# The second token group's first v stage moved into the first work item of a two-layer decoder trunk

## The chip, the cores and the metric

The kernel runs on the 8 cores of one Trainium2 chip. Each core takes one of the 8 prompt sequences (2048 tokens) and 16 of the 128 sample tokens. Nothing passes between the cores. The metric is the device time of the slowest core in microseconds; before the change the median of 3 runs is 446.84 us (446.76 to 447.45).

## What is computed

Two layers with the same shape, then a final RMSNorm. Cut from the reference:

```
h = rmsnorm(x, norm_g)
proj = einsum('btd,de->bte', h, w_in)          # 1024 -> 2560: a_in | a_gate | u | v | b_gate, 512 each
a_out = pool_mix(past + a_in) * silu(a_gate)   # trailing means over 2/4/8/16 tokens minus the token,
                                               # a 128x128 map for each of 4 groups, a channel scale
vn = rmsnorm(v per head of 128) * v_norm_g
b_out = u * (tril(W_s) @ vn + b) * silu(b_gate)   # chunks of 128 tokens, 4 heads
y = x + concat(a_out, b_out) @ w_out           # 1024 -> 1024
```

Outputs are the normalised rows of the prompt and the sample tokens, the last 15 a_in rows (the pooling buffers) and the vn rows of the last chunk, for each layer. Matmuls take bf16 operands; the accumulation, the norms and the residual are float32.

## The kernel before

A core's 16 token tiles (128 tokens each) form four groups G = 0 to 3 of four tiles. The work is a list of eight items (group, layer): (0,0), (1,0), (0,1), (1,1), then the same for groups 2 and 3. `run_item` (L944) writes out one item; n is its number. The rows of 8 tiles lie in `xg`. The order on every engine is the order in which the program emits operations (`S.emit`, L74); each engine runs its list in that order, and waits are put in where an operation reads or overwrites what another made. The PSUM has six banks `pF` for projections, taken in turn (`bankF.alloc`), and two `pT` for transposes; a bank can be taken again when its last reader is done.

An item has these stages on TensorE: v (`proj_tm` at C_V, 32 matmuls of 128x512, one token tile at a time), a_in (32), a_gate (32), b_gate (32) with the four pooling maps `pool_mm` between, then u (32) with the small bias and chunk matmuls, then the output projection `out_mm` (64). At the side, for each tile of v: ScalarE squares it (L633), VectorE sums it by head (L636), GpSimd takes the power -1/2 (L455, L456), and VectorE scales it into `vn_sb` (L648), from the PSUM bank. `pooling` (L583) makes the trailing means of the a_in groups: groups 0 and 1 on GpSimd, the tail of group 1 and groups 2 and 3 on VectorE; VectorE then multiplies the pooled maps into `mix` (L1030). VectorE also adds the output tiles to `xg` (L1107).

At the start of item 0 the rows come from memory, the norm of a tile is `norm_first` (ScalarE square L437 and root, VectorE reciprocal and scaling into one of three `hb` buffers, L474), `norm_tr` transposes a tile on TensorE (L514) and VectorE multiplies it by the gain into `hT` (L518). `idle_mm` issues matmuls whose result nobody reads. The rows of item 1 are normalised and transposed the same way during the output projection of item 0; later items use DMA transposes (`norm_dt`, L526).

All weights are stored as float32 and are cast to bf16 by the DMAs that GpSimd issues, in the program's order: rows x1 to x3, the v block of w_in in four pieces, the gains of v, a_in (two pieces), a_gate, b_gate, the pooling maps, u, then the first half of w_out, x4, x5, the second half, x6, x7, and small tables. x0 comes over SyncE's queue. `prep_bias` (six small VectorE operations, L397 to L404) stands in item 0 between the v matmuls. `load_second` (L932) issues the five w_in blocks of layer 1 and its pooling maps in item 0; these have their own space `win[1]`, which nobody else uses before.

Of the kernel before, what the change touches and what calls it, by code (L numbers as in the profile page):

```python
# [159 lines left out]
def build_program():  # L160
# [32 lines left out]
    with ExitStack() as es:  # L193
# [113 lines left out]

        def load_tile(t, deps=(), eng=SP):
# [11 lines left out]
        PIECES = {(0, C_V): 4, (0, C_AIN): 2}  # L320
# [147 lines left out]
        def norm_first(i):  # L468

            xa = xap(0, i)  # L470
            sq = len(S.all)
            c, rb = rstd_ops(xa, [xbuf(0, i)], D, no_pool=True)
            if i < 3:
                S.emit(DVE, lambda h: h.tensor_scalar(out=hb[:, i % NHB, :], in0=xa, scalar1=rsx[:, c:c + 1], scalar2=None,  # L474
                                                      op0=ALU.mult),
                       reads=[xbuf(0, i), rb], writes=[buf(f"hb{i % NHB}")])
            else:
                S.emit(ACT, lambda h: h.activation(out=hb[:, i % NHB, :], in_=xa, func=AF.Copy, scale=rsx[:, c:c + 1]),
                       reads=[xbuf(0, i), rb], writes=[buf(f"hb{i % NHB}")])
            return S.all[sq]  # L480
# [26 lines left out]
        def norm_tr(G, l, i):  # L507
            j = i % NHB
# [156 lines left out]


# [277 lines left out]
        def run_item(n):  # L944
# [6 lines left out]
            nrm = Norm(nx[0]) if nx is not None else None  # L951
# [6 lines left out]
            banks = [None] * TPG  # L958
            last = HALVES
            if n == 0:  # L960
                def v_part(tiles, *pieces):
                    for j in pieces:
                        for i in tiles:
                            banks[i] = proj_tm(l, i, C_V, banks[i], ((2 * j, 2 * j + 2),))
# [12 lines left out]
                v_part((2,), 0, 1)  # L977
                v_part((0, 1, 2), 2)
                v_part((3,), 0, 1, 2)
                at("pre")  # L980
                last = ((6, 8),)
            pend = None
            for i in range(TPG):
                pf, pfb = proj_tm(l, i, C_V, banks[i], last)
                st2 = v_tile(G, l, i, pf, pfb)
                if pend is not None:
                    pend()
                elif prev is not None:
# [4 lines left out]

            banks = [None] * 4
            last = HALVES
            if n == 0:
                idle_mm(4)
                banks = [proj_fm(l, C_AIN + g * 128, parts=((0, 4),)) for g in range(4)]
                last = ((4, 8),)
            for g in range(4):  # L1000
                pf, pfb = proj_fm(l, C_AIN + g * 128, banks[g], last)
                S.emit(ACT, lambda h, pf=pf, g=g: h.copy(out=a_sb[:, g % 2, HALO:AW], in_=pf[:, 0:GT]),  # L1002
                       reads=[pfb], writes=[buf(f"a_sb{g % 2}")])
                pooling(G, l, g)
            at("a")
            for g in range(4):
                pf, pfb = proj_fm(l, C_AGATE + g * 128)
                S.emit(ACT, lambda h, pf=pf, g=g: h.activation(out=mix[:, g, :], in_=pf[:, 0:GT], func=AF.Silu),
                       reads=[pfb], writes=[buf(f"mix{g}")])
                if nrm is not None and n > 0:  # L1010
                    nrm.square(g)
            if nrm is not None and n > 0:
                nrm.rstd()
# [21 lines left out]
            for hh in range(4):  # L1035
                pf, pfb = proj_fm(l, C_BGATE + hh * 128)
# [4 lines left out]
            if nrm is not None and n > 0:  # L1041
# [3 lines left out]
            def u_mm(hh):  # L1045
                pf, pfb = proj_fm(l, C_U + hh * 128)
# [83 lines left out]
            if n == 0:  # L1130
                nrm.square(0)
                nrm.square(1)
                nrm.rstd(0, 2)
                nrm.scale(0)
                nrm.scale(1)
                out_two((0, 0), (1, 0))
                out_mm(2, 0)
                out_mm(3, 0)
                nrm.square(2)
                nrm.rstd(2, 1)  # L1140
                nrm.scale(2)
                nrm.square(3)
                nrm.rstd(3, 1)
                out_mm(0, 1)
                norm_tr(*nx, 0)
                nrm.scale(3)
                norm_tr(*nx, 1)
                out_mm(1, 1)
                out_mm(2, 1)
                norm_tr(*nx, 2)  # L1150
                out_mm(3, 1)
                norm_tr(*nx, 3)
# [146 lines left out]
```

How the kernel before makes its waits and increments, by code:

```python
    def run_engine(self, e, h, sems):  # L135
        waited = {}
        for op in self.ops[e]:
            for d in op.deps:
                key, val = d.tok
                if waited.get(key, 0) < val:
                    h.wait_ge(sems[key], val)
                    waited[key] = val
            ins = op.fn(h)
            if op.dma is not None:
                ins.then_inc(sems[op.dma], 16)
            elif op.used:
                ins.then_inc(sems[e], 1)
# [1076 lines left out]
def run_sync(S, h, sems):  # L1224
    waited = {}
    ops = S.ops[SP]
    for n, op in enumerate(ops):
        for d in op.deps:
            key, val = d.tok
            if waited.get(key, 0) < val:
                h.wait_ge(sems[key], val)
                waited[key] = val
        if n == len(ops) - 1:
            break
        ins = op.fn(h)
        if op.dma is not None:
            ins.then_inc(sems[op.dma], 16)
```

## Time and profile before

The profiled execution, core 3, the slowest:

| | |
|---|---|
| span from the first to the last instruction | 445.5 us |
| spans of the 8 cores | 442.1 to 445.5 us |
| runs: median of 3 (lowest, highest) | 446.84 us (446.76, 447.45) |
| TensorE matmul busy | 424.4 us, 95% |
| VectorE / ScalarE / GpSimd busy | 297.7 / 176.6 / 154.7 us |
| mean granted TensorE clock, core 3 | 0.997 |

The execution's span stands 1.3 us under the median of the runs; the runs' time has a little more around the span. A line of the busy slices or of the timeline gives start and duration in us of the merged instructions of one kind; "[0.93 <-DMA ...]" is the idle time of that engine just before, and what ended it. In the DMA views "to landing" is the time from the issue to the end of the transfer. A matmul record runs some 0.17 us into the next one, since matmuls are pipelined.

### The profile page before, as it was taken

Reading aid. Unit: us, or ns where it says so; the run is one execution under the profiler, and the core shown is the slowest. Engines: PE = TensorE matmul, PEld = TensorE weight load, DVE = VectorE, ACT = ScalarE, POOL = GpSimd, SP = SyncE. Lnnn points to the kernel's source line nnn. Section 1 sums busy time; section 2 is a strip of 40 time slices with the busy share of each in tenths; the row PEclk is TensorE's granted clock in tenths of the full one; section 3 lists DMA queues with packets and bytes.
Section 4 is the critical chain, followed back from the end, with each engine's and each line's share of the span. In section 5 each row is a group of like instructions: output and inputs, shape, how many; then the busy total and the mean of one; then the engine's idle time right before and its main releaser. Section 6 shows DMA issues by size and latency. Waiting matters only on the chain.

```text
span 445.5 us, 7755 instructions; the slowest of 8 cores (442.1 to 445.5 us)
## 1 busy us (share of the span) xinstructions
PE 424.4 (95%) x2335; PEld 195.6 (44%) x2335; DVE 297.7 (67%) x637; ACT 176.6 (40%) x298; POOL 154.7 (35%) x250
## 2 busy tenths in 40 slices
PE   2888999999999999999999999999999999999993
PEld 1433445444444444444444444444444444444442
DVE  1766646676985687966587666777657655877654
ACT  2434144374123834348233761137312561343235
POOL 8454001710035453751047282082003410462042
PEclk9999999999999999999999999999999999999998
DMA  6999999991709915730548005000060004330013
GB/s 199 177 172 167 213 244 221 177 164 24 99 7 160 160 28 128 224 109 2 60 126 285 8 9 97 1 30 3 3 96 1 2 0 59 89 137 28 1 48 141
DMA packets 36120, 43.43 MB, mean 97 GB/s; under 512 B 27448, under 2 KB 28112, under 8 KB 34512
## 3 DMA queue, kind: packets, MB, share of 16 engines
q0 software_dynamic: 4288, 20.45, 24.3%
q1 hardware_dynamic: 5296, 14.88, 10.8%
q10 hardware_dynamic: 26496, 7.62, 9.8%
q8 instruction: 19, 0.31, 0.3%
q14 instruction: 21, 0.17, 0.1%
HBM read 42.19 MB, written 10.09 MB: 117 GB/s over the span
## 4 chain that ended last, share of the span: by engine, by line
PE 88%; DMA 6%; POOL 2%; issue 1%; DVE 1%; ACT 1%; POOLq 0%; another core or an unknown queue 0%; ACTq 0%; DVEq 0%
PE pF L547 59%; PE pF L1098 23%; DMA win<-win_h 6%; PE pF L1065 2%; PE pF L1027 2%; PE pT L577 1%; POOL win L324 1%; PE pF L577 1%; PE pF L1056 1%; POOL hT L871 1%; PE pT L514 0%; POOL xg L311 0%; POOLq L1202 0%; ACT hT L887 0%
## 5 line engine op out<-in xcount | busy, mean ns | idle before, releaser
L547 PE MATMUL pF<-hT,win 128*128 128x512 bf16 x1024 | 231.3, 379 | 2.8 <-DMA win<-win_h 1.9
L547 PEld LDWEIGHTS pF<-hT,win 128*128 128x128 bf16 x1024 | 98.6, 98 | 118.8 <-issue 5.5
L1098 PE MATMUL pF<-wout,mix 128*128 128x512 bf16 (+1 forms) x520 | 112.5, 376 | 1.1 <-DMA wout<-wout_h 0.9
L1098 PEld LDWEIGHTS pF<-wout,mix 128*128 128x128 bf16 x520 | 50.4, 98 | 60.7 <-issue 2.6
L1107 DVE TENSOR_TENSOR xg<-pF,xg 128x512 f32<-128x512 f32 (+1 forms) x65 | 43.3, 679 | 33.5 <-PE pF L1098 33.1
L455 POOL TENSOR_SCALAR ssx<-ssx 128x1 f32<-128x1 f32 (+3 forms) x24 | 14.6, 607 | 135.7 <-ACT vscr L492 127.7
L547 PE MATMUL pF<-win,hT 128*128 128x512 bf16 x256 | 56.9, 379 | 0.1
L492 ACT ACTIVATE vscr<-xg 128x1024 bf16<-128x1024 f32 x40 | 42.2, 1056 | 33.5 <-DVE xg L1107 20.4
L504 ACT ACTIVATE hb<-xg,ssx 128x1024 bf16<-128x1024 f32 x28 | 30.7, 1141 | 58.8 <-POOL smpb L777 19.4
L633 ACT ACTIVATE vscr<-pF 128x512 f32<-128x512 f32 x32 | 19.1, 597 | 69.3 <-PE pF L547 56.4
L455 POOL TENSOR_SCALAR ss<-ss 128x4 f32<-128x4 f32 (+1 forms) x34 | 9.5, 281 | 94.6 <-DVE ss L636 94.0
L1030 DVE SCALAR_TENSOR_TENSOR mix<-pF,cpk,mix 128x512 bf16<-128x512 f32 x32 | 23.5, 748 | 24.9 <-PE pF L1027 24.9
L1002 ACT COPY a_sb<-pF 128x512 f32<-128x512 f32 x32 | 18.5, 586 | 51.2 <-DVE a_sb L590 25.1
L456 POOL TENSOR_TENSOR ss<-ss,nhalf 128x4 f32<-128x4 f32 (+1 forms) x34 | 36.1, 1061 | 5.0
L547 PEld LDWEIGHTS pF<-win,hT 128*128 128x128 bf16 x256 | 24.7, 98 | 29.8 <-issue 1.0
L648 DVE SCALAR_TENSOR_TENSOR vn_sb<-pF,ss,vg_bc 128x128 bf16<-128x128 f32 x120 | 33.7, 344 | 5.9 <-POOL ss L456 5.6
L1047 DVE TENSOR_TENSOR mix<-pF,mix 128x512 bf16<-128x512 f32 x32 | 22.1, 692 | 15.5 <-PE pF L547 15.1
L610 DVE TENSOR_TENSOR Tt<-Tt 128x512 f32<-128x512 f32 (+3 forms) x40 | 27.9, 697 | 4.2
L636 DVE TENSOR_REDUCE ss<-vscr 128x4 f32<-128x512 f32 x32 | 21.8, 681 | 12.6 <-ACT vscr L633 12.6
L1037 ACT ACTIVATE mix<-pF 128x512 bf16<-128x512 f32 x32 | 18.6, 596 | 25.5 <-PE pF L547 25.4
L619 DVE SCALAR_TENSOR_TENSOR d_sb<-hb,a_sb 128x512 bf16<-128x512 f32 x8 | 5.5, 693 | 26.1 <-POOL halo L617 26.1
L1069 DVE TENSOR_TENSOR mix<-pF,mix 128x512 bf16<-128x512 f32 x32 | 21.2, 685 | 1.0
(113 smaller groups left out, 335.9 us busy)
## 6 DMA issues: line engine op xcount, KB each, us to landing
win<-win_h POOLq DMA_DIRECT2D x8, 1024.0 KB, 48.2
y<-xg SPq DMA_DIRECT2D x12, 512.0 KB, 3.0
xg<-x SPq DMA_DIRECT2D x9, 512.0 KB, 5.1
wout<-wout_h POOLq DMA_DIRECT2D x4, 1024.0 KB, 33.8
xg<-x POOLq DMA_DIRECT2D x7, 512.0 KB, 47.5
win<-win_h POOLq DMA_DIRECT2D x4, 256.0 KB, 12.8
win<-win_h POOLq DMA_DIRECT2D x2, 512.0 KB, 20.2
wout<-stp_h POOLq DMA_DIRECT2D x2, 480.0 KB, 58.1
```

What stands on the lines that cost most here:

```text
L455: S.emit(POOL, lambda h: h.tensor_scalar(out=out, in0=ms, scalar1=EPS, scalar2=None, op0=ALU.add), reads=rd, writes=wr)
L456: S.emit(POOL, lambda h: h.tensor_tensor(out=out, in0=out, in1=expo, op=ALU.pow), reads=wr + [buf("nhalf")], writes=wr)
L492: S.emit(ACT, lambda h: h.activation(out=junk[:, 0:D], in_=xa, func=AF.Square, scale=RD, accum_out=ssx[:, c:c + 1]), reads=[xbuf(self.G, i ...
L504: S.emit(ACT, lambda h: h.activation(out=hb[:, i % NHB, :], in_=xa, func=AF.Copy, scale=rsx[:, c:c + 1]), reads=[xbuf(self.G, i), buf(f"rs ...
L547: r = h.matmul(out=out_ap, lhsT=lhsT(k), rhs=rhs(k), start=(k == 0), stop=(k == 7))
L610: S.emit(PENG, lambda h, dst=dst, src=src, c0=c_from, sh=shift: h.tensor_tensor(out=dst[:, c0:AW], in0=src[:, c0:AW], in1=src[:, c0 - sh:A ...
L636: S.emit(DVE, lambda h: h.tensor_reduce(out=ss4[0:nparts, c, :], in_=sq.rearrange("p (h d) -> p h d", h=4), axis=AX.X, op=ALU.add), reads= ...
L648: r = h.scalar_tensor_tensor(out=out[:, s], in0=pf[0:nparts, s], scalar=rs4[0:nparts, c, hh:hh + 1], in1=vg_bc[0:nparts, l, s], op0=ALU.mu ...
L1030: S.emit(DVE, lambda h: h.scalar_tensor_tensor(out=mix[:, g, :], in0=pf[:, 0:GT], scalar=psc[:, l, g, :], in1=mix[:, g, :], op0=ALU.mult, ...
L1047: S.emit(DVE, lambda h: h.tensor_tensor(out=mix[:, 4 + hh, :], in0=pf[:, 0:GT], in1=mix[:, 4 + hh, :], op=ALU.mult), reads=[pfb, buf(f"mix ...
L1098: r = h.matmul(out=pf[:, 0:w], lhsT=mix[:, k, i * 128:(i + 1) * 128], rhs=wout[l][:, hf, k, c0:c0 + w], start=(k == 0), stop=(k == 7))
L1107: S.emit(DVE, lambda h: h.tensor_tensor(out=xa, in0=pf[:, 0:c.stop - c.start], in1=xa, op=ALU.add), reads=[pfb, xbuf(G, i, c)], writes=[xb ...
```

## The change

What it does, by parts:

1. Item 0 computes v of all eight tiles of groups 0 and 1 (`v_first`): the tiles of group 0 as before by pieces of the weights, then for each of tiles 4 to 7 its norm, transposes and eight v matmuls, one tile after another. Item 1 has no v stage. The transposes of tiles 4 to 7 no longer stand in the output projection of item 0.
2. The normalised rows of tiles 4 to 7 (`hT2`) lie in the u block of `win[1]`; the normalised v of group 1 (`vn2`) in its b_gate block; the raw v of all eight tiles (`vraw`, float32) in its v and a_in blocks.
3. v leaves PSUM by a ScalarE copy (`v_keep`). It is normalised from there later (`v_later`): tiles 0 to 3 at the end of `v_first`, tiles 4 to 7 in the output projection of item 0.
4. The blocks of layer 1 are loaded in another order: a_gate and v at the b_gate stage of item 0, a_in at the start of item 1, b_gate, u and the pooling maps after the first output tile of item 1.
5. x0 to x4 come over SyncE's queue, x5 to x7 over GpSimd's between the v and the a_in block; a_in of layer 0 comes in four pieces; both halves of w_out follow u.
6. `prep_bias` stands after the a_gate stage, behind `pooling` on VectorE. All `hb` scalings of the start are on VectorE. The a_in matmuls are no longer split over the pieces.

```
+        hT2 = win[1][:, C_U // 512, :, :]
+        vn2 = win[1][:, C_BGATE // 512, 0:4, :]
+        vraw = [win[1][:, cb // 512, :, :]... for cb in (C_V, C_AIN)]      # float32, 4 tiles each
+        GUESTS = {C_U: hTb0-3, C_BGATE: vnb0-3, C_V: vraw0-3, C_AIN: vraw4-7}   # waited for by load_win(1, ..)
-        PIECES = {(0, C_V): 4, (0, C_AIN): 2}
+        PIECES = {(0, C_V): 4, (0, C_AIN): 4}
...
-        load_tile(0)
-        for t in range(1, 4):
-            load_tile(t, eng=POOL)
+        for t in range(5):
+            load_tile(t)
         ldma(g_bc[:, 0:258], bsr_d[:, :], buf("bsf"))
         load_win(0, C_V)
+        for t in range(5, 8):
+            load_tile(t, eng=POOL)
+        load_win(0, C_AIN)
         ldma(vg_bc[:, 0, :], vng_d[0], buf("vg_bc0"), eng=POOL)
-        load_win(0, C_AIN)
...
-        load_wout(0, (0,))
-        load_tile(4, eng=POOL)
-        load_tile(5, eng=POOL)
-        load_wout(0, (1,))
-        load_tile(6, eng=POOL)
-        load_tile(7, eng=POOL)
+        load_wout(0)
...
+        def v_keep(t, pf, pfb):
+            S.emit(ACT, lambda h: h.copy(out=vraw[t // 4][:, t % 4, :], in_=pf[:, :]), ...)
+        def v_later(t):
+            src = vraw[t // 4][:, t % 4, :]
+            sq, sqb = ((vscr[:, :], buf("vscr")), (vnf[:, :], buf("vnf")))[t % 2]
+            c, rb = v_stats(0, src, buf(f"vraw{t}"), sq, sqb)
+            return lambda: v_scale(0, src, ...)
...
             if n == 0:
-                hk["pre"] = [prep_bias]
-                hk["bg"] = [lambda: prep_ws(0), load_second]
+                hk["ag"] = [prep_bias]
+                hk["bg"] = [lambda: prep_ws(0), lambda: load_second((C_AGATE, C_V))]
             if n == 1:
+                hk["v"] = [lambda: load_second((C_AIN,))]
...
+                hk["o0"] += [lambda: load_second((C_BGATE, C_U), True)]
...
+            def v_first():
...
                 idle_mm(5, norm_first(0))
                 norm_first(1)
-                norm_tr(0, 0, 0)
+                tr(0)
                 norm_first(2)
                 idle_mm(2)
-                norm_tr(0, 0, 1)
+                tr(1)
+                v_part((0, 1), 0)
                 norm_first(3)
-                idle_mm(4)
-                norm_tr(0, 0, 2)
-                v_part((0, 1), 0, 1)
-                norm_tr(0, 0, 3)
+                idle_mm(3)
+                tr(2)
+                v_part((0, 1), 1)
                 v_part((2,), 0, 1)
+                norm_first(4)
+                tr(3)
                 v_part((0, 1, 2), 2)
                 v_part((3,), 0, 1, 2)
+                v_part((0, 1, 2, 3), 3)
+                for t in range(4, NSLOT):
+                    if t + 1 < NSLOT:
+                        norm_first(t + 1)
+                    tr(t)
+                    v_keep(t - 4, *banks[t - 4])
+                    v_part((t,), 0, 1, 2, 3)
+                for t in range(4, NSLOT):
+                    v_keep(t, *banks[t])
+                v_laters(0, 1, 2, 3)
...
-                idle_mm(4)
-                banks = [proj_fm(l, C_AIN + g * 128, parts=((0, 4),)) for g in range(4)]
...
             if n == 0:
-                nrm.square(0) ... norm_tr(*nx, 3)        # the norms and transposes of item 1
                 out_two((0, 0), (1, 0))
+                for i, (j, hf) in enumerate(((2, 0), (3, 0), (0, 1), (1, 1), (2, 1), (3, 1))):
+                    out_mm(j, hf)
+                    if i < 4: nxt = v_later(4 + i)       # its scaling one step later
```

## Rows read from the trace of the kernel before

**Rows 1.** Who waited for whom, TensorE: us in total, times, longest.
```profile
PE pF L547 <- DMA win<-win_h: 1.9, 2, 1.7
PE pF L1098 <- DMA wout<-wout_h: 0.9, 1, 0.9
```
**Rows 2.** Timeline of TensorE, items 0 and 1: start us, us, instructions.
```profile
18.14 0.61 PE L514 MATMUL pT<-ident,hb 128*128 128x128 bf16 x8
...
23.76 1.03 PE L464 MATMUL pF<-mix 128*128 128x512 bf16 x4
...
34.94 10.52 PE L547 MATMUL pF<-hT,win 128*128 128x512 bf16 x48 [1.66 <-DMA win<-win_h]
...
49.61 1.89 PE L547 MATMUL pF<-hT,win 128*128 128x512 bf16 x8
...
57.84 7.07 PE L1098 MATMUL pF<-wout,mix 128*128 128x512 bf16 x32
...
74.80 7.07 PE L547 MATMUL pF<-win,hT 128*128 128x512 bf16 x32
81.70 17.43 PE L547 MATMUL pF<-hT,win 128*128 128x512 bf16 x80
...
111.52 13.98 PE L1098 MATMUL pF<-wout,mix 128*128 128x512 bf16 x64
```
**Rows 3.** Timeline of ScalarE, item 0.
```profile
7.23 1.06 ACT L437 ACTIVATE vscr<-xg 128x1024 bf16<-128x1024 f32 x1 [3.68 <-DMA xg<-x]
...
22.72 0.60 ACT L633 ACTIVATE vscr<-pF 128x512 f32<-128x512 f32 x1 [4.73 <-PE pF L547]
```
**Rows 4.** Row loads x1 to x3 on GpSimd's queue: first and last issue, landing.
```profile
L311 POOL DMA_DIRECT2D xg<-x x3: 553/558/808, 1.6 to 2.9; - x3
...
DMA to landing us min/median/max: 9.1/9.5/10.8
```
**Rows 5.** Weight loads issued at 6.6, 7.1, 7.6: last a_in piece, a_gate, b_gate.
```profile
L324 POOL DMA_DIRECT2D win<-win_h x3: 619/672/681, 6.6 to 7.6; - x3
...
DMA to landing us min/median/max: 21.6/27.5/33.4
```
**Rows 6.** Timeline of VectorE, item 0.
```profile
9.14 0.76 DVE L474 TENSOR_SCALAR hb<-xg,ssx 128x1024 bf16<-128x1024 f32 x1
...
18.85 1.22 DVE L518 TENSOR_TENSOR hT<-pT,cpk 128x1024 bf16<-128x1024 bf16 x1 [1.04 <-PE pT L514]
19.99 0.28 DVE L397 CAST hb<-g_bc 128x256 bf16<-128x256 f32 x1
...
22.16 0.48 DVE L404 SCALAR_TENSOR_TENSOR bias<-hb,g_bc,Tt 128x256 bf16<-128x256 bf16 x1
23.42 0.69 DVE L636 TENSOR_REDUCE ss<-vscr 128x4 f32<-128x512 f32 x1 [0.77 <-ACT vscr L633]
...
29.29 1.13 DVE L648 SCALAR_TENSOR_TENSOR vn_sb<-pF,ss,vg_bc 128x128 bf16<-128x128 f32 x4
...
35.93 0.69 DVE L619 SCALAR_TENSOR_TENSOR d_sb<-hb,a_sb 128x512 bf16<-128x512 f32 x1 [3.88 <-POOL halo L617]
...
45.86 0.75 DVE L1030 SCALAR_TENSOR_TENSOR mix<-pF,cpk,mix 128x512 bf16<-128x512 f32 x1 [0.77 <-PE pF L1027]
```
**Rows 7.** Timeline of GpSimd: powers of v in item 0, pooling in item 1.
```profile
24.29 0.23 POOL L455 TENSOR_SCALAR ss<-ss 128x4 f32<-128x4 f32 x1 [8.47 <-DVE ss L636]
...
25.81 0.23 POOL L455 TENSOR_SCALAR ss<-ss 128x4 f32<-128x4 f32 x1
...
85.15 0.20 POOL L590 COPY a_sb<-halo 128x16 f32<-128x16 f32 x1
...
89.24 0.20 POOL L617 COPY halo<-a_sb 128x16 f32<-128x16 f32 x1
```
**Rows 8.** Core 6 by stretches: busy us of PE, PEld, DVE, ACT, POOL; granted clock; DMA.
```profile
34.00:37.00 3.00, 3.00 (x8) 1.06 (x7) 2.58 (x7) 0.68 (x2) 3.00 (x6) 0.50 1.03 175
```
**Rows 9.** Timeline of TensorE on core 6, the same stretch.
```profile
33.39 11.78 PE L547 MATMUL pF<-hT,win 128*128 128x512 bf16 x45 [2.15 <-DMA win<-win_h]
```

More of the change, by code:

```diff
@@ L263, in build_program @@
         yd = d_sb[:, :, :].rearrange("p g t -> p (g t)").bitcast(F32)
+        hT2 = win[1][:, C_U // 512, :, :]
+        vn2 = win[1][:, C_BGATE // 512, 0:4, :]
+        vraw = [win[1][:, cb // 512, :, :].rearrange("p k e -> p (k e)").bitcast(F32).rearrange("p (i e) -> p i e", i=4)
+                for cb in (C_V, C_AIN)]
         bsf = g_bc[:, 0:256]
@@ L306, in ldma @@
                           dma=f"c{nxt_ctr('dk')}", deps=deps)
+        GUESTS = {C_U: [f"hTb{i}" for i in range(TPG)], C_BGATE: [f"vnb{i}" for i in range(TPG)],
+                  C_V: [f"vraw{i}" for i in range(4)], C_AIN: [f"vraw{i}" for i in range(4, 8)]}
         def load_tile(t, deps=(), eng=SP):
@@ L330, in load_win @@
                 ks = slice(j * 8 // n, (j + 1) * 8 // n)
-                wdma(win[l][:, cb // 512, ks, :], src[:, ks, :], wbufs(l, cb, ks.start, ks.stop), f"w{l}_{cb}_{j}")
+                guests = [buf(g) for g in GUESTS.get(cb, ())] if l else []
+                wdma(win[l][:, cb // 512, ks, :], src[:, ks, :], wbufs(l, cb, ks.start, ks.stop) + guests, f"w{l}_{cb}_{j}")
         def wbufs(l, cb, k0=0, k1=8):
@@ L468, in norm_first @@
         def norm_first(i):
-            xa = xap(0, i)
+            G, j = divmod(i, TPG)
+            xa = xap(G, j)
             sq = len(S.all)
[L472 to L479, printed above, removed]
+            c, rb = rstd_ops(xa, [xbuf(G, j)], D, no_pool=True)
+            S.emit(DVE, lambda h: h.tensor_scalar(out=hb[:, i % NHB, :], in0=xa, scalar1=rsx[:, c:c + 1], scalar2=None,
+                                                  op0=ALU.mult),
+                   reads=[xbuf(G, j), rb], writes=[buf(f"hb{i % NHB}")])
             return S.all[sq]
@@ L517, in norm_tr, with hT_of, vn_of @@
             S.emit(PE, f_tr, reads=[buf(f"hb{j}"), buf("ident")], writes=[ptb])
-            S.emit(DVE, lambda h: h.tensor_tensor(out=hT[:, :, i * 128:(i + 1) * 128],
+            S.emit(DVE, lambda h: h.tensor_tensor(out=dst[:, :, i * 128:(i + 1) * 128],
                                                   in0=pt[:, :].rearrange("p (k t) -> p k t", k=8),
                                                   in1=gT[:, l, :].unsqueeze(2).broadcast_to([128, 8, 128]), op=ALU.mult),
-                   reads=[ptb, buf(f"gT{l}")], writes=[buf(f"hT{i}")])
+                   reads=[ptb, buf(f"gT{l}")], writes=[buf(f"{tag}{i}")])
+        def hT_of(G, l):
+            return (hT2, "hTb") if (G, l) == (1, 0) else (hT, "hT")
+        def vn_of(G, l):
+            return (vn2, "vnb") if (G, l) == (1, 0) else (vn_sb, "vn")
         def norm_dt(i):
@@ L664, in v_tile, with v_laters @@
             return stage2
+        def v_keep(t, pf, pfb):
+            S.emit(ACT, lambda h: h.copy(out=vraw[t // 4][:, t % 4, :], in_=pf[:, :]), reads=[pfb], writes=[buf(f"vraw{t}")])
+        def v_later(t):
+            src = vraw[t // 4][:, t % 4, :]
+            sq, sqb = ((vscr[:, :], buf("vscr")), (vnf[:, :], buf("vnf")))[t % 2]
+            c, rb = v_stats(0, src, buf(f"vraw{t}"), sq, sqb)
+            dst, tag = vn_of(t // 4, 0)
+            return lambda: v_scale(0, src, buf(f"vraw{t}"), c, rb, dst[:, t % 4, :], buf(f"{tag}{t % 4}"))
+        def v_laters(*ts):
+            pend = None
+            for t in ts:
+                nxt = v_later(t)
+                if pend is not None:
+                    pend()
+                pend = nxt
+            pend()
         xsb = buf("xs")
@@ L950, in run_item @@
             fin = finals.setdefault(G, Finals(G)) if l == 1 else None
-            nrm = Norm(nx[0]) if nx is not None else None
+            nrm = Norm(nx[0]) if nx is not None and n > 0 else None
             def at(place):
@@ L955, in at, with tr @@
                     f()
-            banks = [None] * TPG
-            last = HALVES
-            if n == 0:
+            def v_first():
+                banks = [None] * NSLOT
                 def v_part(tiles, *pieces):
                     for j in pieces:
-                        for i in tiles:
-                            banks[i] = proj_tm(l, i, C_V, banks[i], ((2 * j, 2 * j + 2),))
+                        for t in tiles:
+                            banks[t] = proj_tm(t // TPG, l, t % TPG, C_V, banks[t], ((2 * j, 2 * j + 2),))
+                def tr(t):
+                    norm_tr(t // TPG, l, t % TPG, t % NHB)
@@ new lines, in v_first, with v_stage @@
+                for t in range(4, NSLOT):
+                    v_keep(t, *banks[t])
+                v_laters(0, 1, 2, 3)
+            def v_stage():
+                pend = None
+                for i in range(TPG):
+                    pf, pfb = proj_tm(G, l, i, C_V)
+                    st2 = v_tile(G, l, i, pf, pfb)
+                    if pend is not None:
+                        pend()
+                    elif prev is not None:
+                        prev.store(TPG - 1, (TPG - 2, TPG - 1))
+                    pend = st2
+                pend()
@@ L1000, in run_item @@
+            if n == 0:
+                v_first()
+            elif n > 1:
+                v_stage()
+            at("v")
             for g in range(4):
-                pf, pfb = proj_fm(l, C_AIN + g * 128, banks[g], last)
+                pf, pfb = proj_fm(G, l, C_AIN + g * 128)
                 S.emit(ACT, lambda h, pf=pf, g=g: h.copy(out=a_sb[:, g % 2, HALO:AW], in_=pf[:, 0:GT]),
@@ L1040, in run_item @@
                     pool_mm(hh - 1)
-            if nrm is not None and n > 0:
+            if nrm is not None:
                 for i in range(NHB):
@@ L1064, in f @@
                     for c in range(TPG):
-                        r = h.matmul(out=pf[:, c * 128:(c + 1) * 128], lhsT=vn_sb[:, c, hh * 128:(hh + 1) * 128],
+                        r = h.matmul(out=pf[:, c * 128:(c + 1) * 128], lhsT=vn[:, c, hh * 128:(hh + 1) * 128],
                                      rhs=wsT[:, l, hh, :], start=False, stop=(c == TPG - 1))
                     return r
-                S.emit(PE, f, reads=[buf(f"vn{c}") for c in range(TPG)] + [buf(f"wsT{l}")], writes=[pfb])
+                S.emit(PE, f, reads=[buf(f"{vtag}{c}") for c in range(TPG)] + [buf(f"wsT{l}")], writes=[pfb])
                 S.emit(DVE, lambda h: h.tensor_tensor(out=mix[:, 4 + hh, :], in0=pf[:, 0:GT], in1=mix[:, 4 + hh, :],
@@ L1130, in run_item @@
             if n == 0:
[L1131 to L1135, printed above, removed]
[L1136 to L1152 removed]
+                out_two((0, 0), (1, 0))
+                pend = None
+                for i, (j, hf) in enumerate(((2, 0), (3, 0), (0, 1), (1, 1), (2, 1), (3, 1))):
+                    out_mm(j, hf)
+                    if i < 4:
+                        nxt = v_later(4 + i)
+                        if pend is not None:
+                            pend()
+                        pend = nxt
+                    elif pend is not None:
+                        pend()
+                        pend = None
                 return
```

53 lines of the change are left out of this document (21 added, 32 removed).

## The prediction

> **What bounds the kernel now.** I read the busy table first: TensorE is busy 95% of the span, so only its gaps and the order around them count. The list of waits then says where the gaps are: 1.9 us for a_in and a_gate weights and 0.9 us for the second half of w_out [rows 1], all in items 0 and 1. The timeline of TensorE, read last, shows where a gain could sit: the first four tiles' v ends at 23.76, a_gate begins at 34.94, the output projection of item 0 at 57.84, the v stage of item 1 at 74.80, its a_in at 81.70 [rows 2]. From there TensorE runs without a wait worth naming to the end, so whatever the change does must show in the time at which a_in of item 1 starts. The same stages without waits, from rows: a matmul of 512 columns takes 0.216 us (64 in 13.98 less the 0.17 that a record runs over, 13.8 [rows 2]), so a stage of 32 takes 6.9.
>
> **The sum.** I write down the new start of item 1's a_in stage against 81.70.
>
> *First four tiles (E).* Before, their v ends at E = 23.76 [rows 2]. Now x1 to x4 follow x0 on SyncE's queue while the four v pieces run on GpSimd's. x0 landed at 7.2 [rows 3]; x1 landed at 1.6 + 9.1 = 10.7 and x3 at 2.9 + 10.8 = 13.7, so 1.5 a tile [rows 4]; a block of weights takes 34.6 - 28.2 = 6.4, so a piece of a quarter 1.6 [rows 5]. No row shows rows and weights on two queues at once. If the queues take turns, x4 lands at 7.2 + 4 x (1.5 + 1.6) = 19.6; if the rows go first, at 13.2; if they go last, near 13.7 + 6.4 + 1.5 = 21.6. I take 19.6, since nothing in the rows puts one queue before the other. From the landing to the scaled tile takes 9.90 - 7.23 = 2.67 [rows 3, 6]; that scaling (and gain 3, emitted behind it on VectorE) holds tile 3: gain 1.22 [rows 6], 0.1 to pass it on (the transpose record ends at 18.75, the gain starts at 18.85 [rows 2, 6]), then 14 matmuls, 3.0. E = 19.6 + 2.7 + 1.2 + 0.1 + 3.0 = 26.6, +2.8. Bounds: below, the last v piece cannot land much before 13.7 + 6.4 = 20.1, and eight matmuls follow: 21.8 (-2.0); above 28.6 (+4.8).
>
> The Trainium skill (DMA: Bandwidth & Descriptors, section "Queues, rings and completion order") says that each DMA engine goes round the queues that have work, a packet at a time. By it x4 lands with the turns, at 19.6; served in the order of issue it would be 13.2 and the sum 2.8 or more lower. No run here shows it.
>
> *Tiles 4 to 7.* TensorE's list is transposes, v, transposes, v: it cannot go on to another tile while VectorE writes `hT2`. One tile takes 0.71 from the start of its transposes to the start of its gain (18.14 to 18.85), 1.22 for the gain, 0.1, and 8 matmuls, 1.73 [rows 2, 6]: 3.76, of which some 1.6 is waiting. Four: +15.0. x5 to x7 follow the last v piece at 1.5 each and are normalised before their turn. Bounds: 2.2 a tile if nothing waited (8.7), 4.0 if VectorE is late for each (16).
>
> *What goes.* The v stage of item 1: 81.70 - 74.80 = -6.9. The output projection of item 0 took 74.80 - 57.84 = 17.0 with four transposes and the w_out wait; 64 matmuls alone take 13.8 [rows 2]: -3.2. From 23.76 to a_gate took 11.2 with idle matmuls, waits and a_in; now a_in alone, 6.9: -4.3. These waits do not come back: the four later tiles delay a_in's last piece by 4 x 1.5 to about 34, a_gate to about 41 [rows 5], and TensorE wants them at E + 15 = 41.6 and 48.5; every later block costs 6.4 against a stage of 6.9, and w_out's halves, two tiles (3.0) later than before, are wanted more than 12 later.
>
> *The chain behind tile 7 (S).* This is what is late next. Count from T, the end of v of tile 7 (41.6). ScalarE copies tile 7 until 0.8, then squares tile 0, 0.60 [rows 3], until 1.4: in its list these squares stand behind the copies of all eight tiles. VectorE's list is sum 0, sum 1, scale 0, sum 2, scale 1, sum 3, scale 2, scale 3, at 0.69 a sum and 1.13 a scale; GpSimd's power takes 25.81 - 24.29 = 1.52 a tile [rows 6, 7]. Power 0 ends at 3.8, scale 0 at 5.0, sum 2 at 5.7, scale 1 at 6.8, sum 3 at 7.5, power 3 at 9.1. Only then comes GpSimd's pooling of groups 0 and 1: 85.15 to 89.44, 4.3 [rows 7], until 13.4. VectorE's tail of group 1 and groups 2 and 3 took from 35.93 to 45.09 (45.86 less the 0.77 idle), 9.2 [rows 6]: `d_sb` of group 3 is ready at 22.6. `prep_bias`, now behind it, takes 19.99 to 22.64, 2.65: 25.2. The first L1030, 0.75, ends at 26.0. The first u matmuls take the bank that this L1030 frees. TensorE would get there at 6.9 + 49.61 - 34.94 = 21.6 [rows 2]. So it stands still for 4.5, and 0.3 more for W_s (0.7 on VectorE behind it) and the next banks: S = +4.8. In the kernel before the same L1030 waits for TensorE instead, with 4.5 in hand. Bounds: 0, if the chain overlaps more than the lists say (it needs 4.5 less); 6, if GpSimd and VectorE each take 5% longer.
>
> *Clock.* On core 6 TensorE sat idle for 2.15 us for weights, and right behind it the granted clock was 0.50 for 3 us [rows 8, 9], the lower of its two levels, 1.2 GHz. That cost 1.5. The halt at u is longer, with one matmul in it: +1.5. Bounds: 0, and 3.4 if the thin stretch around 14 to 17, where tile 1 waits for x2, costs the same once more.
>
> *At nothing.* The copies `v_keep`, 8 x 0.6 on ScalarE, lie in its waits for tiles; without that cover 0.6 each. In item 0's output projection VectorE gets four sums and scales, 4 x 1.8, beside eight additions of about 0.7: 12.8 in 13.8; six banks carry the lag of some 3 us, and without them TensorE would lose it. GpSimd's a_in load at the start of item 1 waits for the last scale, some 2.5 into item 1, and item 1's pooling is queued behind it; its chain (4.3 + 9.2) then ends near 17 of the 21.6 in hand. The b_gate and u blocks of layer 1 are issued when item 1's output starts, land some 13.5 later (two times 6.4 and the maps), and are wanted 13.8 + 3 x 6.9 later; what they cost if they came late is that difference, and it is far off. Nothing waits on GpSimd behind these issues but item 2's powers. On SyncE only the bias rows stand behind x1 to x4, and `prep_bias` wants them 40 us later. The DMA transposes of item 2's rows need `hT`, which item 1 no longer reads, so they come earlier; TensorE did not wait for them before, and gains nothing.
>
> Together: 2.8 + 15.0 - 6.9 - 3.2 - 4.3 + 4.8 + 1.5 = +9.7. The profiled execution's 445.5 becomes 455.2; the runs stand 1.3 above it, 446.84 + 9.7 = 456.5. With the bounds of E, S and clock, 449 to 461.
>
> **Rivals.** *The pooling chain keeps up.* S is 0 and the clock stays: 9.7 - 6.3 = +3.4, 450.2. For it: before, the chain had 4.5 in hand. Against it: GpSimd now has four powers ahead of its pooling after T, and `prep_bias` 2.65 on VectorE; it decides if the first L1030 ends before T + 21.5.
>
> *Faster: the rows come early.* x4 lands at 14.7 or before and v of four tiles ends at the bound 21.8, and S is 0: -2.0 + 15.0 - 6.9 - 3.2 - 4.3 = -1.4, 445.4. Only the waits for weights that go away (some 4 in all) pay for the 1.6 waits of tiles 4 to 7. For it: SyncE's queue has x1 to x4 within the first 3 us of issues, and x0 landed before all of GpSimd's rows [rows 3, 4]. Against it: S must be under 1.4.
>
> *Half clock through tiles 4 to 7.* TensorE works 2.2 of each 3.8 us there. At the lower level each tile takes 2.2 more, +8.7 on the forecast: 465.2. For it: core 6 fell after 2.15 idle [rows 9]. Against it: on core 3, with a mean clock of 0.997, an idle of 1.66 before 34.94 brought no such fall [rows 2], and here none is longer than 1.6.
> The Trainium skill (TensorE: Matmul & The Clock Gate, section "HAM oscillation — how this bites in real kernels") says that waits between bursts of matmuls put the clock down again and each burst then starts slow; it speaks for this rival, and core 6's stretch at 0.50 agrees.
>
> **Numbers.** Forecast 0.72, chain keeps up 0.10, rows early 0.09, half clock 0.09. Predicted 456.5. The range leaves out the rows-early case and most of the half clock, 448.5 to 462. About 0.2% (0.9 us) is what a measurement can tell from no change: faster 0.09 (rows early, nearly all of it), same 0.03 (the low end of E with a small S), slower 0.88.
>
> **What would show it.** Right: v of the first four tiles ends near 27; four gaps of about 1.6 before L547 for VectorE's gain; TensorE idle for 4 to 5 us before the first u matmuls, ended by L1030, with the granted clock down behind it; no wait for win or wout; a_in of item 1 near 91; then dense to the end. Wrong, and the time with it: L1030 idle for TensorE in item 0 (then S is 0), the first four tiles done by 22, waits for weights in item 2, or matmuls of 0.43 us between 27 and 42.

## The result, and the profile after

The changed kernel takes 459.9 us (median of 4 runs, 458.89 to 460.97); the kernel before, run beside it, 446.84. The ratio is 1.0275, with a 95% interval of 1.0256 to 1.0293: slower by 13.1 us by the medians, by 12.3 by the ratio. Runs in which part of the cores had a lower granted clock and took much longer are left out of all times, here and below. The forecast was 456.5 with a range of 448.5 to 462.

The profiled execution took 459.43; its slowest core is core 5, with a span of 457.9 (all cores 455.7 to 457.9). TensorE's timeline on that core (start, duration, instructions, in brackets the idle before and what ended it) answers to [rows 2]:

```profile
16.51 0.93 PE L555 MATMUL pF<-win,hT 128*128 128x512 bf16 x2 [3.45 <-DVE hT L520]
...
27.02 0.61 PE L516 MATMUL pT<-ident,hb 128*128 128x128 bf16 x8
29.10 1.89 PE L555 MATMUL pF<-win 128*128 128x512 bf16 x8 [1.48 <-DVE ssx L449]
...
32.92 1.89 PE L555 MATMUL pF<-win 128*128 128x512 bf16 x8 [1.48 <-DVE ssx L449]
...
37.01 1.89 PE L555 MATMUL pF<-win 128*128 128x512 bf16 x8 [1.76 <-DVE win L520]
...
40.93 1.89 PE L555 MATMUL pF<-win 128*128 128x512 bf16 x8 [1.59 <-DVE win L520]
42.65 17.43 PE L555 MATMUL pF<-hT,win 128*128 128x512 bf16 x80
...
65.56 0.38 PE L1073 MATMUL pF<-d_sb,wpool 128*128 128x512 bf16 x1 [1.05 <-DVE hb L401]
68.72 3.57 PE L555 MATMUL pF<-hT,win 128*128 128x512 bf16 x8 [2.79 <-DVE mix L1076]
...
73.60 2.42 PE L555 MATMUL pF<-hT,win 128*128 128x512 bf16 x8
...
79.75 2.54 PE L1146 MATMUL pF<-wout,mix 128*128 128x512 bf16 x11
...
93.56 1.67 PE L555 MATMUL pF<-win 128*128 128x512 bf16 x7
```

Read it by the prediction's letters. E, the end of v of the first four tiles, is 27.02, where the transposes of tile 4 begin (cores 26.4 to 27.7). Four gaps of 1.48 to 1.76 follow, one a tile, ended by VectorE. T, the end of v of tile 7, is 42.65. Then come two halts of 1.05 and 2.79 before the first u matmuls, with the last pooling map between them. Behind them u's first eight matmuls take 3.57, the next eight 2.42 and the later ones 1.89: half clock at first. The a_in stage of item 1 starts at 93.56 (cores 91.5 to 93.6) against 81.70 [rows 2], 11.9 later. From there to the end of the span it is 364.3, and 363.8 before (363.8 to 364.7 over the cores, 363.8 to 364.1 before): nearly all of the loss comes before that point.

The list of TensorE's waits (us in total, times, longest) has no line for win or wout any more, which were the lines of [rows 1]:

```profile
PE pF L555 <- DVE hT L520: 3.6, 2, 3.5
PE pF L555 <- DVE win L520: 3.3, 2, 1.8
PE pF L555 <- DVE ssx L449: 3.3, 3, 1.5
PE pF L555 <- DVE mix L1076: 2.8, 1, 2.8
PE pF L1073 <- DVE hb L401: 1.0, 1, 1.0
```

Here a name has to be read with care: L449 (a reciprocal) and L401 (the first cast of `prep_bias`) stand just behind the operation that TensorE needed in VectorE's list, the gain and `d_sb`.

The chain behind T, first on GpSimd and then on VectorE (the lines answer to [rows 6] and [rows 7]):

```profile
45.00 0.23 POOL L459 TENSOR_SCALAR ss<-ss 128x4 f32<-128x4 f32 x1 [30.79 <-DVE ss L646]
...
50.54 1.11 POOL L460 TENSOR_TENSOR ss<-ss,nhalf 128x4 f32<-128x4 f32 x1
51.61 0.19 POOL L600 COPY a_sb<-halo 128x16 f32<-128x16 f32 x1
...
55.89 0.20 POOL L627 COPY halo<-a_sb 128x16 f32<-128x16 f32 x1
```

```profile
44.13 0.69 DVE L646 TENSOR_REDUCE ss<-vscr 128x4 f32<-128x512 f32 x1 [3.45 <-ACT vscr L643]
...
56.13 0.69 DVE L629 SCALAR_TENSOR_TENSOR d_sb<-hb,a_sb 128x512 bf16<-128x512 f32 x1 [2.46 <-POOL halo L627]
...
65.13 0.18 DVE L637 TENSOR_TENSOR d_sb<-fix_t,a_sb 128x16 bf16<-128x16 f32 x1
65.23 0.29 DVE L401 CAST hb<-g_bc 128x256 bf16<-128x256 f32 x1
...
67.42 0.49 DVE L408 SCALAR_TENSOR_TENSOR bias<-hb,g_bc,Tt 128x256 bf16<-128x256 bf16 x1
67.83 2.06 DVE L1076 SCALAR_TENSOR_TENSOR mix<-pF,cpk,mix 128x512 bf16<-128x512 f32 x3
```

Powers to T + 9.0, pooling of groups 0 and 1 to T + 13.4, `d_sb` of group 3 at T + 22.7, `prep_bias` to T + 25.3, the first L1076 to T + 25.9.

By stretches, core 5 (busy us of PE, PEld, DVE, ACT, POOL with instruction counts; granted clock; DMA share; GB/s):

```profile
16.00:20.00 4.00, 3.49 (x15) 1.89 (x16) 1.60 (x4) 2.33 (x6) 0.00 (x0) 0.58 1.04 208
...
28.00:32.00 4.00, 2.33 (x16) 1.24 (x16) 2.24 (x4) 3.37 (x8) 0.00 (x0) 1.00 1.09 205
32.00:36.00 4.00, 2.33 (x16) 1.24 (x16) 2.24 (x4) 0.59 (x1) 0.00 (x0) 1.00 1.08 184
36.00:43.00 7.00, 4.40 (x26) 2.25 (x27) 1.81 (x2) 0.68 (x2) 0.00 (x0) 1.00 1.00 166
...
68.00:72.00 4.00, 3.28 (x8) 1.05 (x8) 3.15 (x5) 0.00 (x0) 0.00 (x0) 0.50 1.04 214
72.00:76.00 4.00, 4.00 (x24) 2.02 (x24) 1.98 (x3) 0.00 (x0) 0.00 (x0) 0.67 1.00 172
```

The clock falls twice: behind the 3.45 idle before 16.51, and behind the halt at u. Through tiles 4 to 7, where TensorE is busy 2.33 of 4, it stays full.

### The profile page after: what moved, and what is told of

Read it like the earlier page. It is cut to its first block, busy times and chain, and to the rows that moved or that the text cites. A ratio compares the mean times of both kernels' runs of the same rounds, so it can differ in the third digit from the quotient of the medians.

```text
span 457.9 us, 7745 instructions; the slowest of 8 cores (455.7 to 457.9 us)
## 1 busy us (share of the span) xinstructions
PE 429.0 (94%) x2330; PEld 197.3 (43%) x2330; DVE 302.2 (66%) x646; ACT 175.9 (38%) x305; POOL 151.3 (33%) x242
## 4 chain that ended last, share of the span: by engine, by line
PE 85%; DVE 5%; issue 3%; DMA 2%; POOL 2%; ACT 1%; POOLq 0%; DVEq 0%; SPq 0%; ACTq 0%
PE pF L555 56%; PE pF L1146 22%; DMA xg<-x 2%; PE pF L1113 2%; PE pF L1073 1%; DVE Tt L620 1%; PE pT L587 1%; PE pT L516 1%; PE pF L587 1%; DVE win L520 1%; PE pF L1102 1%; DVE hT L520 1%; POOL hT L900 1%; POOL ss L460 0%; DVE d_sb L629 0%
## 5 line engine op out<-in xcount | busy, mean ns | idle before, releaser
L555 PE MATMUL pF<-hT,win 128*128 128x512 bf16 x896 | 204.3, 382 | 2.9 <-DVE mix L1076 2.8
L555 PEld LDWEIGHTS pF<-hT,win 128*128 128x128 bf16 x896 | 86.8, 98 | 105.0 <-issue 7.4
L555 PE MATMUL pF<-win,hT 128*128 128x512 bf16 x224 | 51.4, 384 | 4.0 <-DVE hT L520 3.6
L459 POOL TENSOR_SCALAR ssx<-ssx 128x1 f32<-128x1 f32 (+2 forms) x21 | 12.5, 596 | 106.6 <-ACT vscr L493 98.6
L505 ACT ACTIVATE hb<-xg,ssx 128x1024 bf16<-128x1024 f32 x24 | 26.2, 1142 | 48.2 <-POOL smpb L806 19.4
L555 PE MATMUL pF<-win 128*128 128x512 bf16 x160 | 36.3, 379 | 6.3 <-DVE win L520 3.3
L643 ACT ACTIVATE vscr<-pF 128x512 f32<-128x512 f32 x24 | 14.4, 598 | 61.8 <-PE pF L555 51.9
L1076 DVE SCALAR_TENSOR_TENSOR mix<-pF,cpk,mix 128x512 bf16<-128x512 f32 x32 | 23.3, 747 | 20.3 <-PE pF L1073 20.3
L1093 DVE TENSOR_TENSOR mix<-pF,mix 128x512 bf16<-128x512 f32 x32 | 22.1, 692 | 18.2 <-PE pF L555 16.7
L658 DVE SCALAR_TENSOR_TENSOR vn_sb<-pF,ss,vg_bc 128x128 bf16<-128x128 f32 x88 | 24.7, 344 | 4.4 <-POOL ss L460 4.2
L555 PEld LDWEIGHTS pF<-win 128*128 128x128 bf16 x160 | 15.2, 97 | 24.2 <-issue 6.9
```

What stands on the lines that cost most here:

```text
L459: S.emit(POOL, lambda h: h.tensor_scalar(out=out, in0=ms, scalar1=EPS, scalar2=None, op0=ALU.add), reads=rd, writes=wr)
L555: r = h.matmul(out=out_ap, lhsT=lhsT(k), rhs=rhs(k), start=(k == 0), stop=(k == 7))
L658: r = h.scalar_tensor_tensor(out=out[:, s], in0=pf[0:nparts, s], scalar=rs4[0:nparts, c, hh:hh + 1], in1=vg_bc[0:nparts, l, s], op0=ALU.mu ...
L1076: S.emit(DVE, lambda h: h.scalar_tensor_tensor(out=mix[:, g, :], in0=pf[:, 0:GT], scalar=psc[:, l, g, :], in1=mix[:, g, :], op0=ALU.mult, ...
L1093: S.emit(DVE, lambda h: h.tensor_tensor(out=mix[:, 4 + hh, :], in0=pf[:, 0:GT], in1=mix[:, 4 + hh, :], op=ALU.mult), reads=[pfb, buf(f"mix ...
```

## The experiments

The theory: two waits make the loss. In tiles 4 to 7 TensorE waits for VectorE's gain (about 1.6 a tile). Behind T the chain power, pooling, `prep_bias`, L1076 is 4.5 late, and the halt lowers the clock. The rivals: `prep_bias` alone, or the rows that come late, make the loss; the pooling chain does not matter; or the moved work itself costs it. For the halt one number serves all runs: from T to the start of the output projection, which takes 35.65 to 37.10 in the changed kernel (35.65 to 35.93 without core 5).

**`prep_bias` back out of the chain.** It is called at the end of `v_first`, and beside it the same move is made in the kernel before.

```
-                hk["ag"] = [prep_bias]
...
+                prep_bias()          # in v_first, behind v of tile 7
                 for t in range(4, NSLOT):
                     v_keep(t, *banks[t])
```

> prep_bias stands at the end of v_first, ahead of the copies of tiles 4 to 7, where VectorE had 3.45 us idle. Theory lists (the loss sits where TensorE stands for VectorE's and GpSimd's lists behind tile 7): L1030 ends 2.65 us earlier, the halt before u shrinks from 4.4 to about 1.8 us, and the clock need not fall there: 2.6 to 5.2 us faster than the changed kernel's 459.9, so 454.7 to 457.3. Rival loads (the new order of rows and weights costs the time): no change, 459.9.

```
-                hk["pre"] = [prep_bias]      # kernel before
+                hk["ag"] = [prep_bias]
```

> The kernel before with prep_bias alone moved behind the pooling, as the change has it. Theory lists: VectorE there has 4.5 us in hand before TensorE wants the first L1030, and prep_bias takes 2.65: no change, 446.5 to 447.6. Rival bias (prep_bias in that place costs its 2.65 whatever else stands in the lists): 449 to 450.

455.1 us, ratio to the kernel before 1.0175 (1.0149 to 1.0200): 4.8 come back. In the kernel before, the late `prep_bias` costs nothing: 446.9, 0.9993 (0.9977 to 1.0009). TensorE in the first run, core 3:

```profile
42.28 17.58 PE L555 MATMUL pF<-hT,win 128*128 128x512 bf16 x80
...
66.12 1.89 PE L555 MATMUL pF<-hT,win 128*128 128x512 bf16 x8 [0.28 <-DVE mix L1076]
...
74.35 7.93 PE L1146 MATMUL pF<-wout,mix 128*128 128x512 bf16 x36
```

The wait before u shrinks from 2.79 to 0.28, its matmuls run at 0.216 again, and T to output is 32.04 to 32.08 on all cores: 3.6 to 5.0 less. So 2.65 of VectorE's time bring back more than themselves, because the longer halt also cost the clock. In the kernel before, whose chain has some 3.8 in hand (`d_sb` at 45.09 and 0.75 for L1030, against u at 49.61 [rows 2, 6]), the same 2.65 is free. The late powers alone still leave 2.2 to 2.3 (32.04 to 32.08 against the 29.82 without a halt in the run below that moves the powers); `prep_bias` makes the halt long only where the powers are late too. They add on one chain.

**v of tiles 0 to 3 normalised inside the loop of tiles 4 to 7**, so that the powers are over before T. Beside the edit shown, the squares of tiles 0 to 3 all go into `vnf`.

```
                     v_part((t,), 0, 1, 2, 3)
+                    nxt = v_later(t - 4)
+                    if pend is not None:
+                        pend()
+                    pend = nxt
+                pend()
                 for t in range(4, NSLOT):
                     v_keep(t, *banks[t])
-                v_laters(0, 1, 2, 3)
```

> v of tiles 0 to 3 is normalised inside the loop over tiles 4 to 7, not behind it. Theory lists: GpSimd's powers are done before its pooling, d_sb of group 3 is ready some 17 us after the end of v of tile 7, L1030 ends at 20 against the 21.6 that TensorE needs, so the halt before u and the fall of the clock there go: 6 to 7 us faster than 459.9; VectorE has 3.9 us a tile in the loop against a period of 3.8, so the loop may lose 0.5: 453 to 454.5. Rival loads: no change. Rival bias (prep_bias alone makes the halt): the halt stays at 2 us or more.

458.5, ratio 1.0252 (1.0229 to 1.0275): a miss. The halt is gone (T to output 29.81 on core 3), but a new wait stands in its place. VectorE, then TensorE, core 3:

```profile
36.43 1.14 DVE L658 SCALAR_TENSOR_TENSOR vn_sb<-win,ss,vg_bc 128x128 bf16<-128x128 f32 x4 [2.78 <-DMA vg_bc<-vng_h]
```

```profile
40.06 3.57 PE L555 MATMUL pF<-win 128*128 128x512 bf16 x8 [4.53 <-DVE win L520]
```

The gains of v are loaded behind x5 to x7 and a_in, and the first scaling now wants them early. VectorE waits 2.78, behind it stand the gain and the norm of the next tile, TensorE stands 4.53 and then runs at half clock. I had not looked at what else the moved scaling reads. The next run loads the gains ahead of x5 to x7 and is otherwise the same:

```
+        ldma(vg_bc[:, 0, :], vng_d[0], buf("vg_bc0"), eng=POOL)
         for t in range(5, 8):
             load_tile(t, eng=POOL)
         load_win(0, C_AIN)
-        ldma(vg_bc[:, 0, :], vng_d[0], buf("vg_bc0"), eng=POOL)
```

> e2_v_early once more, with the load of v's gains moved ahead of rows x5 to x7. In e2_v_early the halt before u was gone (29.8 us from the end of v to the output projection, as without halts), but VectorE's first scaling waited 2.8 us for these gains and held the loop. Theory lists: the loop now keeps its 3.8 to 4 us a tile, the halt stays away: 6 to 7 us faster than the changed kernel's 459.9, 453 to 454. Rival (the gains' landing was only the last of several things that held the loop, VectorE being full): 456 or more.

454.9, ratio 1.0157 (1.0126 to 1.0189), between the two expectations. Core 3:

```profile
41.79 17.43 PE L555 MATMUL pF<-hT,win 128*128 128x512 bf16 x80
...
71.61 0.59 PE L1151 MATMUL pF<-wout,mix 128*128 128x512 bf16 x2
```

T to output is 29.81 or 29.82 on all eight cores, so the halt is wholly gone: with the clock it cost 5.8 to 6.1 on seven cores and 7.3 on core 5. That less than this shows in the time is due to T, which on the slowest core is now 45.91 (41.6 on the best; in the changed kernel 42.0 to 43.9). On that core (core 2) row x5 landed only at 26.74, its scaling stands before the gain of tile 4 in VectorE's list, and TensorE ran at 0.63 from 30 to 34: the four tiles took 19.04. On the other seven cores they took 15.63 to 15.65, as in the changed kernel, so a full VectorE is not what holds the loop.

**Transposes one tile ahead.** TensorE gets the transposes of tile t+1 before v of tile t, and the norms come a tile earlier.

```
+                norm_first(5)
+                tr(4)
                 v_part((0, 1, 2, 3), 3)
                 for t in range(4, NSLOT):
+                    if t + 2 < NSLOT:
+                        norm_first(t + 2)
                     if t + 1 < NSLOT:
-                        norm_first(t + 1)
-                    tr(t)
+                        tr(t + 1)
```

> The transposes of tiles 4 to 7 stand one tile ahead of the v matmuls on TensorE. Theory lists: a tile takes 2.2 us in place of 3.9, the four take about 9 in place of 15.6; the halt before u stays as it is: 6 us faster than 459.9, 453 to 455. Rival loads: TensorE then waits for the a_in or a_gate weights instead, and the time moves by under 2 us.

453.0, ratio 1.0124 (1.0104 to 1.0143): 6.9 come back. Core 3:

```profile
27.07 1.89 PE L555 MATMUL pF<-win 128*128 128x512 bf16 x8
...
29.24 1.89 PE L555 MATMUL pF<-win 128*128 128x512 bf16 x8
...
34.88 17.43 PE L555 MATMUL pF<-hT,win 128*128 128x512 bf16 x80
...
60.94 3.07 PE L555 MATMUL pF<-hT,win 128*128 128x512 bf16 x8 [2.79 <-DVE mix L1079]
...
70.75 5.56 PE L1149 MATMUL pF<-wout,mix 128*128 128x512 bf16 x25
```

A tile now takes 2.17 (27.07 to 29.24), four 8.7: the lower bound of the prediction. The halt is still there, unchanged at 2.79, T to output 35.87: the two losses are independent. TensorE comes to wait for a_gate weights on one core only, 0.43, so the rival is out.

**All three together**: transposes ahead, `prep_bias` at the end of `v_first`, and the sums and powers of tiles 0 to 3 within the loop and right behind it.

The edit beside that of the run before:

```
                     v_part((t,), 0, 1, 2, 3)
+                    if t in (5, 6):
+                        late.append(v_later(t - 5))
+                late += [v_later(2), v_later(3)]
+                prep_bias()
                 for t in range(4, NSLOT):
                     v_keep(t, *banks[t])
-                v_laters(0, 1, 2, 3)
+                for f in late:
+                    f()
```

> The three edits together (transposes ahead, the sums of v of tiles 0 to 3 in the loop, prep_bias at its end). Theory lists: E 27 + four tiles 9 + 43.6 without halts, so a_in of item 1 starts near 80 and not 93: 13 us faster than 459.9, 445 to 448, level with the kernel before or a little faster. Rival loads: waits for weights come in the place of the halts, and it stays over 452.

447.0, ratio 0.9997 (0.9984 to 1.0009, 10 runs): level with the kernel before. Core 7, the slowest:

```profile
36.84 7.07 PE L555 MATMUL pF<-hT,win 128*128 128x512 bf16 x32
44.55 10.52 PE L555 MATMUL pF<-hT,win 128*128 128x512 bf16 x48 [0.64 <-DMA win<-win_h]
...
67.46 13.98 PE L1154 MATMUL pF<-wout,mix 128*128 128x512 bf16 x64
81.27 1.03 PE L555 MATMUL pF<-win 128*128 128x512 bf16 x4
```

Item 1's a_in starts at 81.27, against 81.70 on the slowest core before [rows 2]. A first wait for weights, 0.64 before a_gate, is back (0.3 to 0.8 on five of the cores). So the whole loss of 12.3 to 13.1 is these two waits with their clock (6.9 by the run before, 5.8 to 6.1 by T to output, 12.7 to 13.0 together), and the moved work without them gains nothing that could be measured: over the eight cores that a_in starts at 80.1 on average, as in the kernel before. No version here beats the kernel before.

**The clock by itself.** The halt stays, but idle matmuls fill it: 5 before the last `pool_mm`, 14 behind it.

```
+            if n == 0:
+                idle_t(5)      # 128x512 matmuls into a bank of the transposes, read by nobody
             pool_mm(3)
+            if n == 0:
+                idle_t(14)
             u_mm(0)
```

> The changed kernel with matmuls that nobody reads in the halt before u (5 before the last pooling map, 14 behind it), into a transpose bank; the halt itself stays at 4.4 us. Theory clock (the fall of the granted clock behind the halt costs some 2.5 us by itself): u runs at 0.216 us a matmul from its start, 2 to 2.5 us faster than 459.9, 457.4 to 457.9. Rival (the fall costs nothing, since VectorE bounds the u stage there anyway): no change.

458.6 and 458.3 (two runs, too few for a ratio), against 459.9: 1.3 to 1.6 faster, less than the 2 to 2.5 expected. Core 3, timeline and stretch:

```profile
64.83 3.18 PE L479 MATMUL pT<-wout,ones 128*128 128x512 bf16 x14
67.85 1.89 PE L566 MATMUL pF<-hT,win 128*128 128x512 bf16 x8
...
76.08 6.21 PE L1161 MATMUL pF<-wout,mix 128*128 128x512 bf16 x28
```

```profile
68.00:72.00 4.00, 4.00 (x29) 1.86 (x27) 3.90 (x7) 0.00 (x0) 0.00 (x0) 1.00 1.06 223
```

The clock stays at 1.00 and u at 0.216. T to output is 34.33 to 34.38 on all cores. Against 29.82 without a halt the standing still is 4.5; against 35.65 to 35.93 the clock behind it costs 1.3 to 1.6, and 2.75 on core 5. The gain in time rests on two runs; the stretch from T to output shows it on every core. The 2.5 that I expected is near core 5's price, and that is not a fixed one. In the run with the transposes ahead every core stands still for 2.8 before u and for 0.8 to 1.05 before the last pooling map, but T to output goes from 34.29 on core 5 to 37.10 on core 1. On core 5 the clock does not fall there; it is 1.00 from 62 to 66:

```profile
63.72 1.89 PE L555 MATMUL pF<-hT,win 128*128 128x512 bf16 x8 [2.79 <-DVE mix L1079]
```

**Rows ahead of the weights.** x1 to x4 go on GpSimd's queue, before the v pieces, as in the kernel before.

```
-        for t in range(5):
-            load_tile(t)
+        load_tile(0)
+        for t in range(1, 5):
+            load_tile(t, eng=POOL)
```

> Rows x1 to x4 on GpSimd's queue ahead of the v pieces, in place of SyncE's queue beside them. Theory turns (the two queues take turns, which makes the rows late): x4 lands near 15 and not 18 to 19, the last piece near 22, v of the first four tiles ends near 24 and not 27, 3 us faster than 459.9: 456.5 to 457.5. Rival (the pieces bound the first four tiles anyway): within 1 us of 459.9.

459.9, ratio 1.0277 (1.0249 to 1.0305): no gain, a miss. x4 did land earlier, in time for ScalarE's square at 13.5 to 15.8 instead of 17.7 to 20.0, but the v pieces landed later: the first v matmuls start at 14.7 to 18.7 instead of 11.9 to 13.7. The time is the one that the rival gave. Core 2, timeline and stretch, and then core 3:

```profile
18.68 1.86 PE L556 MATMUL pF<-win,hT 128*128 128x512 bf16 x4 [4.86 <-DMA win<-win_h]
...
30.30 0.61 PE L517 MATMUL pT<-ident,hb 128*128 128x128 bf16 x8
```

```profile
16.00:24.00 8.00, 5.33 (x19) 2.31 (x19) 2.30 (x5) 1.18 (x4) 1.49 (x3) 0.50 1.03 251
```

```profile
14.72 1.02 PE L556 MATMUL pF<-win,hT 128*128 128x512 bf16 x4 [2.36 <-DMA win<-win_h]
...
24.29 0.61 PE L517 MATMUL pT<-ident,hb 128*128 128x128 bf16 x8
```

E is 24.29 on core 3 and 30.30 on core 2, where TensorE stood 4.86 for the first piece with the granted clock at 0.50 from 16 to 24. Core 3 gains 2.5 on the changed kernel and core 2 loses 2.6, and the slowest decides.

## Why the prediction was right, point by point

**Sign and mechanism** held: the tile-by-tile order and the chain behind T, each shown by the run that removes it. The forecast of 456.5 came out 3.4 short in the runs. In the profile, item 1's a_in starts at 93.56 instead of 81.70 + 9.7 = 91.4, which is 2.2 of it. Another 0.5 lies behind that start, most of which is core 5 against core 3 (core 5 needs 364.1 there before the change too); and 0.7 lies around the span, where the median of the runs stands 2.0 above the profiled span and not 1.3.

**E**: 26.6 forecast, 27.0 measured, but by another way than I worked out. x4 landed at 18.33 on core 5, a little before the 19.6. What held tile 3 was not its scaling: the gain of tile 3 waited for TensorE's transposes at 21.91, which came late while TensorE ran at 0.58 from 16 to 20 (about 1.7 by the estimate under Clock). I had that second fall only in a bound ("the thin stretch around 14 to 17"). The two misses nearly cancel, so the closeness of E is luck.

For x4 the Trainium skill (DMA: Bandwidth & Descriptors, section "Queues, rings and completion order") has the DMA engines go round the queues that have work; 17.7 to 20.0 over the cores agrees with the 19.6 of turns, not with 13.2 of the rows first or 21.6 of the rows last.

**Tiles 4 to 7**: 15.0 forecast, 15.6 measured. Two tiles take 3.81, near the 3.76 worked out; the last two take 4.09 and 3.92, since their matmuls start 0.42 and 0.25 behind the gain's end instead of 0.15. Why, no run tells. The run with the transposes ahead gives the waiting in the four together: 6.9.

**What goes, and nothing at win and wout**: no wait for weights is left in core 5's list (on core 3 one of 1.10 is, for the first v piece). With all three edits these terms ask for 2.8 + 8.7 - 6.9 - 3.2 - 4.3 = -2.9, a start of item 1's a_in at 78.8. Core 4 does start it at 78.27, but core 7 at 81.27: there T is 36.84 instead of 26.6 + 8.7 = 35.3, and T to output 30.62 instead of 29.82, 0.64 of it the wait at a_gate. The kernel before has the same spread, 78.3 to 81.7 over the cores, since not all of them have core 3's waits: its output projection of item 0 takes 17.0, that of the others 15.6 to 17.1. So a gain that is worked out on the slowest core's waits for weights is not one on the next slowest.

**S**: 4.8 forecast; 4.5 measured with the clock held (34.33 to 34.38 against 29.82). The chain was foretold step by step to 0.1: powers at 9.1 (9.0), pooling at 13.4 (13.4), `d_sb` at 22.6 (22.7), `prep_bias` at 25.2 (25.3). The 4.5 in hand before the change was misread: it leaves out L1030's own 0.75, and 3.8 is left.

**Clock**: the term that was mis-sized. I took 1.5 once, from core 6 [rows 8, 9]. The fall behind the halt cost 1.3 to 1.6 on seven cores, but 2.75 on core 5, whose span is the longest; and there was the earlier fall at 16 to 20, which by estimate costs 1.7 on core 5 (5 idle and v matmuls, 8 transposes and 4 matmuls from 16.51 to 20.56, 4.05; at 0.216 a matmul and 0.44 for the transposes they take 2.38). So of the 2.2 by which item 1's a_in is later than forecast, E has 0.4, the tiles 0.6, the halt with its clock 1.0 (7.3 against 6.3); the rest is rounding. Core 5 does not set the time alone: core 2 starts that a_in at 93.61 with the cheaper clock (T to output 35.93), because there E is 27.74 and the four tiles take 16.12. Why core 5 got its clock back later than the others is open.

**Rivals.** "The pooling chain keeps up" is out: L1076 ends a halt on every core. "Rows early" is out by E, and the run that brings them early shows that it would not have paid. "Half clock through tiles 4 to 7" is out: 1.00 there on core 5. The Trainium skill (TensorE: Matmul & The Clock Gate, section "HAM oscillation — how this bites in real kernels") has waits between bursts pull the clock down; on core 5 gaps of 1.5 to 1.8 between bursts of 2.2 did not, those of 3.45 and of 1.05 and 2.79 did.

## What to carry to other kernels

Work that is moved up to where its data come one by one needs its producer a step ahead in the in-order lists; transposes, gain, matmuls in one tile's order cost 1.7 a tile, and one tile of lead removes it. Before moving the side work of a stage, write down each list behind the move and follow the longest chain to its next consumer: here a chain with 3.8 us in hand had its powers and 2.65 of `prep_bias` put off behind T and came out 4.5 late, though the second of these by itself was free. A wait of 3 us on TensorE is to be priced with the clock that may fall behind it, as a range over the cores (here 0 to 2.75) and not as one figure.

## Not expected of the hardware

The rows and the weights seem to share one flow in the first 20 us (DMA share 1.04 and 208 GB/s from 16 to 20 in the changed kernel): bringing x4 some 4 us earlier made the first v piece late, to where TensorE waited 2.36 on one core and 4.86 on another, with the same program and the same bytes. Before the change the cores' spans differ by 3.4 us, and in that run by 5.4; which core suffers is not to be foreseen from one core's trace. And the clock falls unevenly: the same halt (1.05 and 2.79 idle) cost seven cores 1.3 to 1.6 and one core 2.75 in the changed kernel, and nothing on core 5 of the run with the transposes ahead.
